# Modulation split over two stages, and scale and shift moved behind the first stage

## The edit

The two stages that loaded the constants are gone; their loads go into the first stage. That stage scales rows by the inverse root, turns them with a plain transpose and copies them out without scale and shift, in three groups; it makes only modulation block 0 (shift and scale of the first norm) behind the turning, and loads the gates' first weights and has them split on GpSimd. The gates' stage applies scale and shift on VectorE and ScalarE, unit by unit, under the products of its first two tiles. The other 4096 modulation columns are made in the local attention: eight blocks of 512 columns, each of four 512 KB loads, 32 products of 128 columns on four column groups and a transpose, every third step from step 3, in spare columns of the output banks.

```diff
...
+    def __init__(self, nc, s, ident, conds, w_ada, b_ada, mod, banks, ring=None, part=None, W=512, silu=None, per=1):
+        self.W, self.BLOCK, self.NC = W, 4 * W, W // P
+        part = part or (0, 6 * D // self.BLOCK)
         self.first, self.BLOCKS = part[0], part[1] - part[0]
-        self.LOADS = self.BLOCKS * KT
+        self.banks_of = [banks[b % len(banks)] for b in range(self.BLOCKS)]
+        self.per = per
+        self.STEPS = KT // per
...
+    def load(self, eng, start=0, stop=None):
+        for e in range(start, self.LOADS if stop is None else stop):
+            b, r = self.first + e // self.STEPS, e % self.STEPS
             if e >= self.ring:
                 eng.wait_ge(self.w_used[e % self.ring], e // self.ring)
-            eng.dma_start(self.w[e % self.ring], self.w_ada[k * P:(k + 1) * P, b * self.BLOCK:(b + 1) * self.BLOCK]
-                          ).then_inc(self.w_full[e % self.ring], 16)
+            rows = self.w_ada[r * self.per * P:(r + 1) * self.per * P, b * self.BLOCK:(b + 1) * self.BLOCK]
+            eng.dma_start(self.w[e % self.ring].rearrange("p (i c) -> p i c", i=self.per),
+                          rows.rearrange("(i p) c -> p i c", p=P)).then_inc(self.w_full[e % self.ring], 16)
...
+        if r == 0 and b >= len(self.banks):
+            pe.wait_ge(self.put, b - len(self.banks) + 1)
         pe.wait_ge(self.w_full[e % self.ring], 16 * (e // self.ring + 1))
-        for q in range(4):
-            mm = self.nc.tensor.matmul(self.banks[b][32 * q:32 * q + 32, :], self.silu_sb[:, k],
-                                       self.w[e % self.ring][:, q * self.W:(q + 1) * self.W], start=(k == 0),
...
+                sp.dma_start(ident, consts[0]).then_inc(ident_loaded, 16)
                 for t in range(TT):
                     src = x[t * P:(t + 1) * P, :] if t < L // P else ctx[t * P - L:(t + 1) * P - L, :]
                     sp.dma_start(rows[:, t], src).then_inc(row_loaded[t], 16)
-                m.load(sp)
+                    if t == 1:
+                        sp.dma_start(g_rows[:], g_vec.rearrange("(k p) -> k p", p=P)).then_inc(g_loaded, 16)
+                m.load(sp, 0, 4)
+                ahead.load(sp, source)
+                m.load(sp, 4)
+                sp.dma_start(ones, consts[1]).then_inc(ones_loaded, 16)
+                sp.wait_ge(ones_loaded, 16)
...
+            def copy(eng, e, u):
+                k, t0, n = tiles[u]
+                eng.wait_ge(turned, u + 1)
+                if e:
+                    ins = nc.scalar.activation(xn[:, k, t0:t0 + n], ph[:, u % BANKS, 0:n], ACT.Copy)
+                else:
+                    ins = nc.vector.tensor_copy(xn[:, k, t0:t0 + n], ph[:, u % BANKS, 0:n])
+                ins.then_inc(copied[e], 1)
...
+                for i in range(NS):
+                    for t in rows_of[i]:
+                        act.wait_ge(row_loaded[t], 16)
+                        if t:
+                            act.wait_ge(squared, t)
+                        nc.scalar.activation(sq[:], rows[:, t], ACT.Square, accum_out=rs[:, t:t + 1]).then_inc(squared, 1)
+                    act.wait_ge(mean_done, i + 1)
+                    own = rs[:, rows_of[i][0]:rows_of[i][-1] + 1]
+                    nc.scalar.activation(own, own, ACT.Sqrt).then_inc(rooted, 1)
+                    if i:
+                        for u in units_of[i - 1][1::2]:
+                            copy(act, 1, u)
+                for u in units_of[NS - 1][1::2]:
...
+                        mm = nc.tensor.transpose(ph[:, u % BANKS, i * P:(i + 1) * P], rows[:, t, k * P:(k + 1) * P], ident)
                     mm.then_inc(turned, 1)
+                pe.wait_ge(ident_loaded, 16)
                 m.turn_conds(pe)
                 pe.wait_ge(g_loaded, 16)
-                nc.tensor.transpose(pm[:, 2, 0:KT], g_rows[:], ident[0:KT, 0:KT]).then_inc(g_turned, 1)
+                nc.tensor.transpose(ph[:, 6, 0:KT], g_rows[:], ident[0:KT, 0:KT]).then_inc(g_turned, 1)
+                for u in range(len(tiles)):
+                    turn(u)
                 for e in range(KT):
                     m.multiply(pe, e)
                 m.turn(pe, 0)
...
+                    dve.wait_ge(squared, rows_of[i][-1] + 1)
+                    nc.vector.tensor_scalar(own, own, 1.0 / D, EPS, ALU.mult, ALU.add).then_inc(mean_done, 1)
+                    if i:
+                        for u in units_of[i - 1][0:4:2]:
+                            copy(dve, 0, u)
+                    dve.wait_ge(rooted, i + 1)
+                    nc.vector.reciprocal(own, own).then_inc(inv_done, 1)
+                    dve.wait_ge(inv_done, i + 1)
+                    for t in rows_of[i]:
+                        nc.vector.tensor_scalar(rows[:, t], rows[:, t], rs[:, t:t + 1], None, ALU.mult
+                                                ).then_inc(scaled, 1)
+                    if i:
+                        for u in units_of[i - 1][4::2]:
+                            copy(dve, 0, u)
+                for u in units_of[NS - 1][0::2]:
+                    copy(dve, 0, u)
                 m.read_out(dve, 0)
-                m.put_out(dve, 0).then_inc(biased, 1)
+                m.put_out(dve, 0)
                 dve.wait_ge(g_read, 1)
-                dve.wait_ge(biased, 1)
+                dve.wait_ge(m.put, 1)
                 for n in range(2):
-                    last = nc.vector.scalar_tensor_tensor(gain[:, n], col(mod, 1, n), 1.0, g[:], ALU.add, ALU.mult)
-                last.then_inc(gained, 1)
-                dve.wait_ge(gained, 1)
-                for u, (k, t0, n) in enumerate(tiles):
-                    j = 0 if t0 < L else 1
-                    dve.wait_ge(turned, u + 1)
-                    if u >= 4:
-                        e = 0 if u - 4 in own[0] else 1
-                        dve.wait_ge(lo_done[e], own[e].index(u - 4) + 1)
-                    nc.vector.tensor_scalar(whole[:, u % 4, 0:n], ph[:, u % 5, 0:n], gain[:, j, k:k + 1],
-                                            mod[:, k:k + 1, j], ALU.mult, ALU.add).then_inc(whole_done, 1)
-                    if u and u - 1 in own[0]:
-                        lo(dve, 0, u - 1)
-                if NU - 1 in own[0]:
-                    lo(dve, 0, NU - 1)
-                for b in range(1, m.BLOCKS):
-                    m.read_out(dve, b)
-                    m.put_out(dve, b)
+                    nc.vector.scalar_tensor_tensor(gain[:, n], col(mod, 1, n), 1.0, g[:], ALU.add, ALU.mult)
...
-def load_matrix(nc, name, dram, dst):
-    with Stage(nc, name) as s:
-        loaded = s.sem("loaded")
-        with nc.Block() as block:
-            @block.sync
-            def _(sp):
-                sp.dma_start(dst[:], dram).then_inc(loaded, 16)
-                sp.wait_ge(loaded, 16)
...
+                w.load(sp, 1, 0, by_tiles(w_gl)[:, :, P:2 * P])
+                with sp.Fori(1, NT // 2) as i:
...
+                for c, (t0, n) in enumerate(LAT):
+                    for b in range(2):
+                        pe.wait_ge(w.split_done[b], 1)
+                        for k in range(KT):
+                            if b == 0:
+                                pe.wait_ge(lo_done, c * KT + k + 1)
+                            for j, (wt, hx) in enumerate(((w.hi, h[0]), (w.hi, h[1]), (w.lo, h[0]))):
+                                mm = nc.tensor.matmul(ps[:, b, c], wt[b][:, k], hx[:, k, t0:t0 + n],
+                                                      start=(k + j == 0), stop=(k == KT - 1 and j == 2))
+                        if c == len(LAT) - 1:
+                            mm.then_inc(ps_full[b], 1)
+                with pe.Fori(1, NT // 2) as i:
...
+                def low(u):
+                    k, t0, n = units[u]
+                    dve.wait_ge(hi_done, u + 1)
+                    dve.wait_ge(whole_done, u + 1)
+                    nc.vector.tensor_tensor(h[1][:, k, t0:t0 + n], whole[:, u % 4, 0:n],
+                                            h[0][:, k, t0:t0 + n].bitcast(F32), ALU.subtract).then_inc(lo_done, 1)
+                for u, (k, t0, n) in enumerate(units):
+                    j = 0 if t0 < L else 1
+                    if u >= 4:
+                        dve.wait_ge(lo_done, u - 3)
+                    nc.vector.tensor_scalar(whole[:, u % 4, 0:n], xn[:, k, t0:t0 + n], gain[:, j, k:k + 1],
+                                            mod[:, k:k + 1, j], ALU.mult, ALU.add).then_inc(whole_done, 1)
+                    if u:
+                        low(u - 1)
+                low(len(units) - 1)
...
+                for k, t0, n in units:
+                    j = 0 if t0 < L else 1
+                    nc.scalar.activation(h[0][:, k, t0:t0 + n], xn[:, k, t0:t0 + n], ACT.Identity,
+                                         scale=gain[:, j, k:k + 1], bias=mod[:, k:k + 1, j]).then_inc(hi_done, 1)
...
+        side = beside(s, [pO[:, b, 256:384] for b in (1, 0)])
+        at = {3 + 3 * b: b for b in range(side.BLOCKS)}
...
```

(170 more changed lines are left out.)

12 lines of the change are left out of this document (3 added, 9 removed).

## What the kernel has to compute

```python
def rmsnorm(x, g):
    xf = x.astype(jnp.float32)
    y = xf * lax.rsqrt(jnp.mean(xf * xf, axis=-1, keepdims=True) + NORM_EPS)
    return (y * g.astype(jnp.float32)).astype(x.dtype)

def modulate(h, shift, scale):
    return h * (1 + scale) + shift

def trunk_layer(x, xc, c, c_ctx, cos, sin, w_ada, b_ada, norm1_g, w_in, sink, conv_w,
                decay_w0, decay_w2, iclr_a0, iclr_a2, gate_g2, k_k, k_a, r_k, lnx_w, lnx_b,
                w_branch_attn, w_branch_rwkv, w_out, norm2_g, w_mlp_up, w_mlp_down, update_ctx):
    B, L, D = x.shape
    Lc = xc.shape[1]
    mod = (jax.nn.silu(c) @ w_ada + b_ada).reshape(B, 1, N_MOD, D)
    shift1, scale1, gate1, shift2, scale2, gate2 = [mod[:, :, i] for i in range(N_MOD)]
    modc = (jax.nn.silu(c_ctx) @ w_ada + b_ada).reshape(N_MOD, D)

    h = modulate(rmsnorm(x, norm1_g), shift1, scale1)
    hc = modulate(rmsnorm(xc, norm1_g), modc[0], modc[1])
    q, k, v, rw, gl = jnp.split(h @ w_in, IN_SPLITS, axis=-1)
    qc, kc, vc, rwc, glc = jnp.split(hc @ w_in, IN_SPLITS, axis=-1)

    q = apply_rope(q.reshape(B, L, N_Q_HEADS, HEAD_DIM), cos, sin)
    k = apply_rope(k.reshape(B, L, N_KV_HEADS, HEAD_DIM), cos, sin)
    v = v.reshape(B, L, N_KV_HEADS, HEAD_DIM)
    kc = kc.reshape(B, Lc, N_KV_HEADS, HEAD_DIM)
    vc = vc.reshape(B, Lc, N_KV_HEADS, HEAD_DIM)
    ya = latent_window_attention(q, k, v, kc, vc, sink)

    r_l, v_l, hg_l, kk_l, dirs_l = rwkv_prepare(short_conv(rw, conv_w), decay_w0, decay_w2,
                                               iclr_a0, iclr_a2, k_k, k_a)
    r_c, v_c, hg_c, kk_c, dirs_c = rwkv_prepare(short_conv(rwc, conv_w), decay_w0, decay_w2,
...
```

## The kernel as it stood

| what | us |
|---|---|
| median of the timed runs | 4724.61 (4720.53 to 4728.79) |
| span of the profiled execution | 4726.1 |
| TensorE busy | 4233.2 (90%) |
| VectorE busy | 2118.9 (45%) |
| first load of the first stage issued | 5.43 |
| ten squares with their sums on ScalarE, first to last start | 12.78 to 23.94 |
| last modulation block written | 85.31 |
| first and last start of the gates' products that read the high parts | 92.6 and 267.8 |
| first and last start of the local attention's scores | 361.3 and 520.0 |

### Profiler output for the unedited kernel

The page is one execution under the profiler, slowest core; times in us unless marked ns, Lnnn a source line. Parts: engine busy times, 40 slices in busy tenths (PEclk is TensorE's granted clock), DMA queues, the critical chain, the costliest instruction groups (busy, mean ns, idle before and its releaser), DMA issues. The chain is left out here.

```text
span 4726.1 us, 84105 instructions
## 1 busy us (share of the span) xinstructions
PE 4233.2 (90%) x36546; PEld 3362.7 (71%) x36546; DVE 2118.9 (45%) x3120; ACT 1364.6 (29%) x2020; POOL 1148.9 (24%) x891
## 2 busy tenths in 40 slices
PE   6997896899888999999989889997999688998898
PEld 3876784888874578888867648874777484886676
DVE  2017545555543233423422144426666404443897
ACT  2115202322221110000012133313665312332676
POOL 2320122544432223333321012121221112211211
PEclk9999997999999999999999889998999888998999
DMA  7310100000017211111131000027998310002899
GB/s 286 102 50 7 47 26 28 3 3 3 3 50 289 85 36 49 49 49 45 48 107 36 26 24 1 19 107 274 303 307 260 99 43 24 1 23 85 314 371 306
DMA packets 320398, 471.59 MB, mean 100 GB/s; under 512 B 43537, under 2 KB 201194, under 8 KB 310866
## 3 DMA queue, kind: packets, MB, share of 16 engines
q1 hardware_dynamic: 299602, 391.22, 24.1%
q0 software_dynamic: 17024, 63.11, 4.8%
q10 hardware_dynamic: 3456, 12.58, 0.7%
HBM read 416.52 MB, written 50.33 MB: 99 GB/s over the span
## 5 line engine op out<-in xcount | busy, mean ns | idle before, releaser
L3979 DVE TENSOR_TENSOR l_experts_lo<-l_raw_room,l_experts_hi 128x1024 fp32r<-128x1024 f32 x256 | 299.7, 1219 | 48.6 <-ACT l_experts_hi L3912 48.1
L3912 ACT ACTIVATE l_experts_hi<-l_raw_room 128x1024 fp32r<-128x1024 f32 x256 | 255.6, 1057 | 61.0 <-DMA l_raw_room<-in_w_up_dram 38.2
L185 PE MATMUL mlp_ps<-h_hi,mlp_w_hi 128*128 128x512 f32 x512 | 201.9, 394 | 7.9 <-DVE h_lo L595 7.9
L185 PE MATMUL mlp_ps<-h_lo,mlp_w_hi 128*128 128x512 f32 x512 | 200.9, 392 | 0.0
L185 PE MATMUL mlp_ps<-h_hi,mlp_w_lo 128*128 128x512 f32 x512 | 200.8, 392 | 0.0
L2327 ACT ACTIVATE mlp_hid_hi<-mlp_pos 128x1024 f32 x32 | 34.0, 1062 | 570.6 <-DVE mlp_pos L2337 570.6
L1741 POOL TENSOR_TENSOR rec_lv<-rec_ab,rec_masks 128x512 f32<-128x512 f32 x120 | 145.6, 1234 | 206.6 <-DVE rec_ab L1657 152.6
L160 POOL CAST mlp_w_hi<-mlp_w 128x1024 fp32r<-128x1024 f32 x64 | 66.8, 1043 | 498.4 <-issue 228.0
L185 PE MATMUL mlp_ps<-mlp_hid_hi,mlp_w_hi 128*128 128x512 f32 x448 | 174.3, 389 | 0.0
L185 PE MATMUL mlp_ps<-mlp_hid_lo,mlp_w_hi 128*128 128x512 f32 x448 | 174.3, 389 | 0.0
L185 PE MATMUL mlp_ps<-mlp_hid_hi,mlp_w_lo 128*128 128x512 f32 x448 | 174.3, 389 | 0.0
(11 more groups left out here) (744 smaller groups left out, 11479.4 us busy)
## 6 DMA issues: line engine op xcount, KB each, us to landing
l_raw_room<-in_w_gate_dram SPq DMA_DIRECT2D x128, 512.0 KB, 6.7
l_raw_room<-in_w_up_dram SPq DMA_DIRECT2D x128, 512.0 KB, 7.8
l_experts_raw_down<-in_w_down_dram SPq DMA_DIRECT2D x64, 1024.0 KB, 8.0
rec_out_w_ada<-in_w_ada_dram SPq DMA_DIRECT2D x24, 1024.0 KB, 12.4
mlp_w<-in_w_mlp_up_dram SPq DMA_DIRECT2D x32, 512.0 KB, 3.9
mlp_w<-in_w_mlp_down_dram SPq DMA_DIRECT2D x32, 512.0 KB, 3.6
l_choose_w_ada<-in_w_ada_dram POOLq DMA_DIRECT2D x16, 1024.0 KB, 16.2
l_in_w<-in_w_in_dram SPq DMA_DIRECT2D x18, 512.0 KB, 3.9
```

Source lines behind the costliest of these rows:

```text
L185: mm = self.nc.tensor.matmul(ps[0:rows, c, 0:n], w[b][:, k, 0:rows], x[:, k, t0:t0 + n], start=(k + j == 0), stop=(k == kt - 1 and j == 2))
L3912: nc.scalar.activation(hi[:, q % RING], piece(e, u), ACT.Copy).then_inc(hi_done, 1)
L3979: nc.vector.tensor_tensor(lo[:, q % RING], piece(e, u), hi[:, q % RING].bitcast(F32), ALU.subtract).then_inc(lo_done, 1)
```

## Measured

Run time went down by 0.72%.

The changed kernel takes 4689.54 us (4687.19 to 4693.54, 4 runs) beside 4724.01 us of the kernel before in the same rounds: a ratio of 0.9928, 95% interval 0.9917 to 0.994. In the later round, that of the experiments, it took 4682.02 us beside 4722.63 us: 0.9908, interval 0.9891 to 0.9926. It is faster by 34 to 41 us.

The account below looks back on a forecast made before the run. The prediction took the path to the first gates product as the bound: 92.6 - 51 - 5 = 37 us earlier, less 12 in the local attention, 25 us gained, so 4700 us, range 4686 to 4713.

Parts of the forecast that it names:

- the 47.5 us between gain and first product: Before the first gates product at 92.62: scale and shift, two modulation blocks and gates' weights, all claimed on the path.
- the new stage would bring the gain at about 48 and the product at about 51: First stage: modulation behind scaling and turning; gain at about 48 in place of 45, first gates product at about 51.
- VectorE would pace the first eight groups of three products: Gates' stage: two VectorE passes per group, about 11 us where products need about 5.5; gives back some 5.
- the eight modulation blocks would add about 12 us to the local attention: Local attention: each block needs 2 to 3.5 us, of which about 1 hides; eight add about 12.
- the local attention would end 25 us earlier: After the local attention: gates' stage ending 37 us earlier, less 12 for the blocks, leaves 25 us gained.
- The way to a slower kernel: Side blocks take 6 us or more, eight add over 45, first gates product at 60: about 4735; slower 0.05.

## Review

### Why the prediction came out right, and where its sum was off

The main cause: two trains of work stood between the first modulation block and the gates' products, and the change takes both away from there at once. Before, the gain vector was ready at 45.2 us and the first gates product came at 92.6. In between the DMA queue brought two more modulation blocks (16 MB, 40 us at 2.48 us a piece), with the norm's 24 scale-and-shift units under them, and then the gates' own weights took over 7 us. In the changed kernel, which moves both, the first product comes at 50.7 (47.5 in a second execution). With the blocks moved alone it comes at 77.5, since the passes end at 69.7 and the weights still follow: 4711.4 us beside 4722.6. With everything but the blocks moved it comes at 88.2, since the loads set the end: 4723.2 us, no gain. Together they give 34 to 41 us. One move saves what it lifts above the other train, and no more.

- That the 47.5 us between gain and first product lie on the path, and that the new stage would bring the gain at about 48 and the product at about 51: measured 48.4 and 50.7. This step held.
- That VectorE would pace the first eight groups of three products, at about 11 us, and so give back some 5 us in the gates' stage: the size of the first part came out by luck, and a second part was missed. The eight groups took 12.3 and 11.4 us in two executions, where the kernel before took 7.1 to 7.9, and the whole stage gave back 8.2 and 6.9 us. But VectorE's pace was 1.06 us a group and not 1.4 to 1.5, and with the second weight tile split by ScalarE and VectorE the eight groups took 8.5 us, so that this pace alone costs about 1 us. What was missed is that GpSimd splits that tile in that very stretch: its 2.40 us subtraction held a VectorE subtraction for 2.83 us in place of 0.69, TensorE waited 2.68 us and went on at half level (granted clock 0.50 over the next 6 us). With the tile split by ScalarE and VectorE the stage took 179.8 us in place of 182.6 to 183.9, and the granted clock from 47 to 64 us was 0.90, in place of 0.78 in the execution with GpSimd whose first product comes at 47.5 us too. The other 3 us, for which the sum had no term, have the size of the slower products with the tile loaded ahead, told below.
- That the eight modulation blocks would add about 12 us to the local attention: twice too much; they add 5.9 (172.1 against 166.2 us). The term that was mis-sized most is the length of a block. Twelve us for eight blocks, with 1 us of each hidden, means 2.5 us a block; it takes 1.96 us of TensorE. The row that it was read from, twenty records in 1.26 us on two column groups, gives 4.0 us for the block's 64 records on two groups and 2.0 on four, and the block uses four. What hides was nearer: the step with the first block grows by 0.5 us and those with the others by 0.7, so 1.3 to 1.5 us of each block hide, in TensorE's wait ahead of the scores, which is gone in these steps.
- That the local attention would end 25 us earlier: 26.9 in the first pair of traces, 27 to 35 with each trace of either kernel set beside each of the other. The loss in the gates' stage that was too small and the one in the local attention that was too large partly cancel there. By 26.9 us alone the kernel would take about 4697 us. The remaining 7.5 us of the first pair lie behind the changed code, where the forecast had no term. Two more traces of the unchanged kernel have that stretch 8 to 10 us shorter than its first one, so a single pair shows no effect there. But the timed runs of the changed kernel in the two rounds (4687.2 to 4693.5 and 4680.2 to 4682.8 us) don't overlap, and why they differ stays open. So 4689.5 lies near the low end of the forecast range of 4686 to 4713 partly by what the forecast didn't see, and the 4682.0 of the later round lies 4 us below it.
- The way to a slower kernel, blocks of 6 us or more because TensorE stalls for their loads: nothing of it was seen; each block ran through in 1.95 to 1.96 us, a third of that. Its time was also added up wrong: a first product at 60, 5 us given back and 45 us more in the local attention make about 4742 us and not 4735.

On VectorE and GpSimd, the Trainium skill says on its page "SBUF — State Buffer", section "Who interferes with whom", that a VectorE instruction with two inputs in SBUF contends with a GpSimd instruction that reads there, and that the pair of ports that the two share is an exclusive lock. The trace agrees: the VectorE subtraction that began at 54.83 us, 0.13 us behind GpSimd's at 54.70, ended at 57.66, only 0.56 us behind GpSimd's end at 57.10, where it takes 0.69 us undisturbed.

### What to carry to other kernels

Where a stage is ended by two trains that run beside each other, price each move by what the other train then leaves: here moving the loads alone gave 11 us, moving the passes and weights alone nothing, both together 34 to 41. Work with loads of its own fits into a stage whose engines wait in turn; the wait of the engine that does the work was a fair guide to what hides (1.1 us read, 1.3 to 1.5 hidden), and the length of the work is to be scaled from rows in the form that it will have, here four column groups and not two. When VectorE begins to pace TensorE, look at what GpSimd does in the same microseconds: moving it took 3 to 4 us off the gates' stage here, though the total didn't show it.

### What the runs showed that was not expected

The products with the weight tile that is loaded ahead are slower than those with the stage's own tile, at a full granted clock in both. Starts of TensorE's products late in the changed gates' stage:

```profile
223.23 0.40 PE L185 MATMUL gates_ps<-h_hi,gates_first_hi 128*128 128x512 f32 x1
223.46 0.39 PE L185 MATMUL gates_ps<-h_lo,gates_first_hi 128*128 128x512 f32 x1
223.69 0.40 PE L185 MATMUL gates_ps<-h_hi,gates_first_lo 128*128 128x512 f32 x1
223.93 0.39 PE L185 MATMUL gates_ps<-h_hi,gates_w_hi 128*128 128x512 f32 x1
...
226.65 0.39 PE L185 MATMUL gates_ps<-h_hi,gates_w_hi 128*128 128x512 f32 x1
226.88 0.39 PE L185 MATMUL gates_ps<-h_lo,gates_w_hi 128*128 128x512 f32 x1
227.10 0.39 PE L185 MATMUL gates_ps<-h_hi,gates_w_lo 128*128 128x512 f32 x1
```

The first three are 0.233 us apart, the last three 0.225; over the 384 products of the eight tiles that use the buffer loaded ahead, that is about 3 us, nearly as much as GpSimd cost. The two tiles differ in where their buffers lie; why that matters wasn't tried.

One kernel's span differs by up to 11.7 us from trace to trace (4691.7 and 4680.0 for the changed one), and part of it is TensorE's clock after a wait: the last sixteen transposes of the first stage took 3.41 us at a granted clock of 0.55 in one execution and 2.07 us at 1.00 in the other. A difference of a few microseconds between two single traces, in code that is the same, is not yet an effect.
